# Fewer matmuls on ones ahead of the first product, and the first input part on ScalarE's queue

## The edit

The seven matmuls on ones become three. The first half of input tile 0 and then its second half are issued from ScalarE's queue, around the vectors; SyncE's queue keeps the weights and the later parts. Tiles 2 and 3 come as two parts of 512 KB in place of one of 1024 KB, so there are six parts, and the fourth of them has no piece of the weights ahead of it.

```diff
-X_PARTS = [(0, 1), (1, 2), (2, 4), (4, 6), (6, 8)]
-X_PART_OF = (0, 1, 2, 2, 3, 3, 4, 4)
+X_PARTS = [(0, 1), (1, 2), (2, 3), (3, 4), (4, 6), (6, 8)]
+X_PART_OF = (0, 1, 2, 3, 4, 4, 5, 5)
...
             for i, (k0, k1) in enumerate(X_PARTS):
-                load_forget(i)
+                if i != 3:
+                    load_forget(i - (i > 3))
                 if i < 2:
 
-                    sp_.dma_start(x_raw[:, i, 0:HALF], xT[i, :, 0:HALF]).then_inc(sem[f"xa{i}_in"], 16)
-                    sp_.dma_start(x_raw[:, i, HALF:], xT[i, :, HALF:]).then_inc(x_in[i], 16)
+
+                    if i == 1:
+                        sp_.dma_start(x_raw[:, i, 0:HALF], xT[i, :, 0:HALF]).then_inc(sem[f"xa{i}_in"], 16)
+                        sp_.dma_start(x_raw[:, i, HALF:], xT[i, :, HALF:]).then_inc(x_in[i], 16)
                     continue
...
             pe.wait_ge(sem["ones_made"], 1)
-            for _ in range(7):
+            for _ in range(3):
                 pe.matmul(ps[:, 7, :], ones[:], ones[:, 0:1].broadcast_to([P, HALF]), start=True, stop=True)
...
+            act.dma_start(x_raw[:, 0, 0:HALF], xT[0, :, 0:HALF]).then_inc(sem["xa0_in"], 16)
             act.dma_start(vec[:], vecs).then_inc(sem["vec_in"], 16)
+            act.dma_start(x_raw[:, 0, HALF:], xT[0, :, HALF:]).then_inc(x_in[0], 16)
             forget_hi(0)
             act.wait_ge(sem["vec_in"], 16)
```

More of the change, by code:

```diff
@@ L118 @@
 C_ALL = C_MASK + LEVELS * P
-X_PARTS = [(0, 1), (1, 2), (2, 4), (4, 6), (6, 8)]
-X_PART_OF = (0, 1, 2, 2, 3, 3, 4, 4)
+X_PARTS = [(0, 1), (1, 2), (2, 3), (3, 4), (4, 6), (6, 8)]
+X_PART_OF = (0, 1, 2, 3, 4, 4, 5, 5)
 SEMS = """
-vec_in ident_in negm_in mask_in xa0_in xa1_in x0_in x1_in x2_in x3_in x4_in f0_in f1_in f2_in f3_in f4_in f5_in
+vec_in ident_in negm_in mask_in xa0_in xa1_in x0_in x1_in x2_in x3_in x4_in x5_in f0_in f1_in f2_in f3_in f4_in f5_in
 raw0_in raw1_in raw2_in raw3_in raw4_in raw5_in raw6_in raw7_in raw8_in raw9_in raw10_in xown_in gfin_in
@@ L242, in build @@
         raw_in = [sem[f"raw{i}_in"] for i in range(11)]
-        x_in = [sem[f"x{i}_in"] for i in range(5)]
+        x_in = [sem[f"x{i}_in"] for i in range(6)]
         f_in = [sem[f"f{i}_in"] for i in range(6)]
```

## The computation

```python
h = rms_norm(x, g_mix[l])
q_a, f_a, i_a, o_a, q_b, k_b, v_b = jnp.split(h @ w_in[l], IN_OFFSETS, axis=-1)
y_a = hgrn2_mixer(q_a, f_a, i_a, o_a, lb_all[l], g_hgrn[l])
```

## Baseline

| | us |
|---|---|
| median of 3 runs | 471.19 (471.17 to 471.83) |
| the profiled execution's own time | 471.12 |
| its span, slowest core | 469.3 (cores 468.2 to 469.3) |
| PE busy | 462.6 (99%) |
| PE's share of the chain that ended last | 95% |
| issue to landing of an input part of 256 KB, median | 6.1 |
| granted TensorE clock, mean of the span | 0.998 |

### One profiled run, no edit

One profiled execution on the slowest core, in us unless ns is written; L12 is line 12 of the kernel. 1 busy time (PEld: TensorE's weight loads), 2 busy tenths in 40 slices (PEclk: granted clock), 3 DMA queues, 4 the chain that ended last, 5 costly groups with the idle time before them and its releaser, 6 DMA issues.

```text
span 469.3 us, 6022 instructions; the slowest of 8 cores (468.2 to 469.3 us)
## 1 busy us (share of the span) xinstructions
PE 462.6 (99%) x2368; PEld 385.3 (82%) x2368; DVE 331.9 (71%) x331; ACT 290.3 (62%) x317; POOL 0.2 (0%) x4
## 2 busy tenths in 40 slices
PE   9999999999999999999999999999999999999995
PEld 4887888888888888888888999888888788888884
DVE  4794975660577886765635679798954799998973
ACT  5874765152456547553436878778556888777744
POOL 0000000000000000000000000000000000000000
PEclk9999999999999999999999999999999999999999
DMA  7945031214050150525225999999995769999911
GB/s 221 329 130 179 2 123 58 89 32 148 0 180 25 66 180 0 180 90 180 89 91 170 307 345 334 345 336 328 346 330 209 268 214 323 334 338 345 342 77 45
DMA packets 14668, 90.66 MB, mean 193 GB/s; under 512 B 1712, under 2 KB 2224, under 8 KB 4656
## 3 DMA queue, kind: packets, MB, share of 16 engines
q1 hardware_dynamic: 13632, 88.35, 55.8%
q10 hardware_dynamic: 1008, 1.93, 1.3%
HBM read 89.74 MB, written 0.52 MB: 192 GB/s over the span
## 4 chain that ended last, share of the span: by engine, by line
PE 95%; DVE 2%; issue 1%; ACT 1%; ACTq 0%
PE ps L367 53%; PE ps L354 12%; PE ps L391 9%; PE ps L849 6%; PE ps L398 2%; PE ps L550 2%; PE ps L663 1%; PE ps L599 1%; PE ps L539 1%; PE ps L380 1%; DVE sn L1050 1%; PE ps L525 1%; PE ps L793 1%; PE ps L774 1%; PE ps L526 1%
## 5 line engine op out<-in xcount | busy, mean ns | idle before, releaser
L893 DVE TENSOR_TENSOR W_lo<-raw,W_hi 128x2048 fp32r<-128x2048 f32 x77 | 174.8, 2287 | 48.7 <-ACT W_hi L1387 48.6
L1387 ACT ACTIVATE W_hi<-raw 128x2048 fp32r<-128x2048 f32 x77 | 146.5, 1916 | 41.2 <-PE ps L367 30.6
L367 PE MATMUL ps<-W_hi,X_hi 128*128 128x512 f32 x172 | 68.8, 400 | 0.0
L367 PE MATMUL ps<-W_hi,X_lo 128*128 128x512 f32 x172 | 67.2, 391 | 0.0
L367 PE MATMUL ps<-W_lo,X_hi 128*128 128x512 f32 x172 | 67.0, 389 | 0.0
L367 PEld LDWEIGHTS ps<-W_hi,X_lo 128*128 128x128 f32 x172 | 32.3, 188 | 7.1
L367 PEld LDWEIGHTS ps<-W_lo,X_hi 128*128 128x128 f32 x172 | 32.4, 188 | 6.2
L367 PEld LDWEIGHTS ps<-W_hi,X_hi 128*128 128x128 f32 x172 | 32.3, 188 | 6.3 <-issue 0.2
L367 PE MATMUL ps<-W_hi,x2T_hi 128*128 128x512 f32 x88 | 35.2, 400 | 0.0
L367 PE MATMUL ps<-W_hi,x2T_lo 128*128 128x512 f32 x88 | 34.5, 392 | 0.0
L367 PE MATMUL ps<-W_lo,x2T_hi 128*128 128x512 f32 x88 | 34.3, 390 | 0.0
(11 more groups left out here) (251 smaller groups left out, 878.4 us busy)
## 6 DMA issues: line engine op xcount, KB each, us to landing
raw<-weights SPq DMA_DIRECT2D x78, 1024.0 KB, 11.4
x_raw<-x_t SPq DMA_DIRECT2D x3, 1024.0 KB, 12.4
x_raw<-x_t SPq DMA_DIRECT2D x4, 256.0 KB, 6.1
F_raw<-forget SPq DMA_DIRECT2D x1, 576.0 KB, 13.5
X<-x_own ACTq DMA_DIRECT2D x1, 512.0 KB, 10.2
gfin<-g_final_rows ACTq DMA_DIRECT2D x1, 512.0 KB, 10.0
F_raw<-forget SPq DMA_DIRECT2D x1, 448.0 KB, 16.5
mask<-constants ACTq DMA_DIRECT2D x1, 448.0 KB, 3.6
```

The source lines that it names most:

```text
L367: mm = pe.matmul(bank, a(kx + k), w, start=(first and k == 0 and n == 0), stop=(last and k == 3 and n == 2), skip_group_check=True)
L893: dve.tensor_tensor(W_lo[s][:], raw[RAW_SLOT[u]][:], W_hi[s][:].bitcast(F32), ALU.subtract).then_inc(sem["w_lo"], 1)
L1387: return act.activation(dst, src, func, **kw)
```

## Forecast, written ahead of the run

TensorE was taken to bound the kernel, start included. Real work beginning 3.6 to 4.0 us earlier, less 0.5 to 1 us of cold work, left about 3.1 us: 468.1 us, 8 times in 10 between 467.0 and 469.9.

## Measured

The edit cost 0.51% of the run time.

The changed kernel takes 473.68 us (median of 4 runs, 473.33 to 473.87); the kernel before takes 471.22 us on the same measure. The ratio is 1.0051, with a 95% interval of 1.0038 to 1.0063: 2.5 us slower, where 3.1 us faster was forecast.

A forecast was written before the change was run, and what follows sets the result against it.

The forecast's parts named there:

- the input's first half land 1 to 1.5 us earlier: Kernel start: input's first half leaves at about 0.74 instead of 1.18 us, on a queue with less ahead, landing 1 to 1.5 us earlier.
- its rounding end at 6.0 to 6.6 us: Kernel start: rounding of the input's first half, from 6.78 us on before the change, would end at 6.0 to 6.6 us.
- the ones end at 6.2 us: TensorE's start: eight passes on ones are removed; the six cold ones left, 0.855 us each, end near 6.2 us.
- the real work begin 3.6 to 4.0 us earlier: TensorE's start: with fewer ones and input rounded sooner, the real matmuls would begin 3.6 to 4.0 us earlier.
- gave back 0.5 to 1 us for work at the lower clock: First real matmuls: the first microsecond, perhaps two with a small gap, is still cold, costing 0.5 to 1 us.
- the real passes to follow the ones almost at once: TensorE's start: real passes continue the busy ones almost at once, so a clock kept at or put to 1.2 GHz was thought unlikely.
- The strongest way to a slower kernel: After the ones: gap or thin supply means 1.2 GHz for some 10 us of work, ending near 477 us; slower had chance 0.05.
- the forecast gain: Whole kernel: about 3.1 us left from the earlier real work after the cold work is paid; faster had chance 0.86.
- supply behind the start would hold with the new single parts: Tile 2 of the contraction: needed near 15 us instead of 18.35, the new single parts should bring it before that.
- a shift reaches the end: After the start: TensorE has no idle time up to the tail, ScalarE and VectorE move with it, so about 3.1 us reaches the end.

## Afterwards

### Why the prediction was wrong

The main cause of the slower kernel is this: three matmuls on ones end at 5.5 to 6.5 us, the first real one can't begin before 8.3 to 10.4 us, and in the gap or within about 1 us behind it the clock of TensorE falls to 1.2 GHz on six cores of eight. On the slowest core the first real work up to the third input tile took 10.69 us in place of the 8.30 us of a core that kept its clock. With the new queues and parts but seven matmuls on ones the kernel took 471.17 us against 471.21 before, with five 471.16, with three 473.68. The first rounding of the input is late in all three (it begins at 7.95, 8.06 and 8.35 us on the mean of the cores, against 6.10 before); what differs is the gap.

- The prediction had the input's first half land 1 to 1.5 us earlier from ScalarE's queue, and its rounding end at 6.0 to 6.6 us. This step failed, and it opened the gap in which the clock fell. The rounding ended at 8.2 to 10.3 us, and it began 2.2 us later on the mean of the cores than before. It waited last for the vectors (24 KB, with the gain that the rounding scales by), which the prediction had not priced at all: 7.7 us to land on the slowest core, behind 256 KB on their own queue, where they had taken 3.2. Yet the half itself was late too: with the vectors placed first they landed in 2.8 to 3.5 us, the rounding then waited for the half, and its mean start moved by 0.3 us at most. The Trainium skill, "DMA: Bandwidth & Descriptors", section "Queues, rings and completion order", states that each DMA engine takes packets in turn from the queues that have work for it, and that a transfer's semaphore is raised only after that engine's earlier writes, across its queues. By that rule, the trace agrees in direction: with large parts on both queues the 24 KB behind one of them landed late, and so did the first weights on SyncE's queue (rounded from 6.77 us in place of 3.83 on the slowest cores compared). Why four of the cores also got fewer bytes (0.87 to 0.93 MB in the first 8 us, where each had moved 1.24 to 1.35) was not settled.
- It had the ones end at 6.2 us, which held (5.5 to 6.5), and the real work begin 3.6 to 4.0 us earlier, which didn't. On the slowest core it began 0.3 us earlier at most: 9.79 us, against the 10.05 us that tile 2 at 18.35 less 8.30 us of work gives for before (the trace of before records the first real matmul at 9.77 us, where the last ones are still under way). With the queues left alone, three matmuls on ones did bring a start of 6.8 to 7.9 us on six cores and earlier on two. So the removed ones were real time; the other half of the change took the room back.
- It gave back 0.5 to 1 us for work at the lower clock, and took the real passes to follow the ones almost at once; they followed 1.8 to 4.1 us later. The clock cost 1.6 to 2.8 us on the six cores where it fell (9.86 to 11.12 us for the work that takes 8.30). The strongest way to a slower kernel was named in its kind, a gap after the ones and the clock behind it, but sized at 10 us of extra time, and any slower kernel was given 1 chance in 20.
- The sum on the slowest core is 0.26 us won and 2.39 lost, 2.13 net, which is the shift of tile 2.
- It took one core for eight. Two cores did what it said in part: 468.0 and 467.6 us where they had 468.8 and 468.7. The time is set by the worst core, so a fall of clock on one core of eight is enough. With three matmuls on ones and the old queues, two cores fell in the traced execution (468.4 and 468.5 us beside 466.9 to 467.5), and the ratio was 0.9990, with an interval that reaches 1.0003: even without the late input, the forecast gain was not there.
- That supply behind the start would hold with the new single parts was not put to the test. In the changed kernel no core waited at tile 2, but the earliest began it at 16.60 us, not near 15 us as forecast. With the parts as before and three matmuls on ones, four cores waited 0.4 to 1.5 us there. That a shift reaches the end was right: 2.13 us at tile 2, 2.2 us in the span.

What stays open is which share of the late landing of the first half comes from the second queue and which from issuing more within the first two microseconds; no run moved the input back to SyncE's queue with the new parts kept.

### What to carry to other kernels

Filler work ahead of the first input did two things here: passes on ones went from 0.85 to 0.43 us as the clock rose, and with five or seven matmuls in place of three the clock stayed up until the input was there. Cut it against the latest landing of the slowest core, not against the landing of the trace before, above all when the same change touches the transfers. And a second queue didn't make the first transfer faster here, where both queues then carried large parts. Look at everything that the first consumer waits for: here 24 KB of vectors came last, and with them out of the way the input was hardly earlier.

### What the hardware showed beyond that

- The same gap doesn't always end the same way. Over the traces of the runs with three or five matmuls on ones, gaps of 1.76 us and less never led to a fall, those of 2.29 us and more were followed by one on every core, and between them a core fell at 1.84 and at 2.05 and kept its clock at 1.85, 1.90 and 2.07 us.
- The rise varies too: before the change the same fourteen passes on ones ended between 8.95 and 10.33 us on the eight cores. The core with the earliest end had the shortest span (468.2 us), the one with the latest the longest (469.3). The Trainium skill's page "TensorE: Matmul & The Clock Gate" says in the section "Part 1: The HAM clock gate" that the number of cold matmuls at a kernel's start varies from run to run; the trace shows such a spread among the cores of one execution.
- The profile shows a granted clock of 1.00 in the first microseconds, while passes take 0.85 us there and 0.43 later. At the start of a span the durations tell the clock, the column doesn't.
- Neighbouring cores were served unequally with the changed queues and parts. In the first 8 us one core of each pair moved 0.87 to 0.93 MB and the other 1.37 to 1.40, 2.25 to 2.31 a pair; before, each core moved 1.24 to 1.35, 2.57 to 2.65 a pair. With five matmuls on ones and the same queues it was 0.94 to 0.99 and 1.47 to 1.55. The core that got less was the one whose input came late. What decides which of two it is no run shows.
